# A two-layer decoder trunk: input arrays transposed ahead of the launch, and a new order of the opening

## The diff under test

`x`, `mem` and `w_s` are handed to the device transposed, and five weight arrays are laid out by column tiles, so that a unit of 128x1024 lies in one block of memory, 4 KB a partition (512 bytes a piece before). The opening has no transposes on TensorE. `x` is loaded in five pieces, three of the first 512 tokens and two of the others, and ScalarE and VectorE split the pieces from SBUF. The first three weight units are split by ScalarE and VectorE too; GpSimd begins with the fourth, after the third piece of x. The first pair's units come as keys, values, queries, and TensorE projects them in this order, the values whole, ahead of the queries. In the second half of x the last two splits stand around the first logits. In layer 1, `w_s` is masked by GpSimd as before and split directly, without the 12 transposes. The turn of `mem` for layer 1 stays.

```diff
 def cols(w, c0):
-    return w[:, bass.ds(c0, P)].rearrange("(k p) c -> p k c", p=P)
+    return w[bass.ds(c0, P), :]
 def letters(p):
-    return "qkv" if p >= NMP else "kqv"
+    return "qkv" if p >= NMP else "kqv" if p else "kvq"
...
-        fills = [spread("turn", 0, 0, 0, (8,)), spread("q", 0, 1, 0, (8,)), spread("k", 1, 0, 1, (4, 4)),
+        fills = [spread("turn", 0, 0, 0, (8,)), spread("q", 0, 1, 0, (4, 4)), spread("k", 1, 0, 1, (4, 4)),
...
+def ready_at(what, g, h, k):
+    if (what, g, h) == ("k", 0, 0) and k % 4 == 0:
+        return gm[0]("xt_low", k // 4 + 1)
+    if (what, g) == ("q", 0) and (h, k) in [piece[:2] for piece in X_PIECES]:
+        return gi("xt_low", [piece[:2] for piece in X_PIECES].index((h, k)) + 1)
+    return None
...
# attention_act, layer 0
-            turn_act(act, gi, 7, bb=x_banks(7))
         for g, n in begin:
             exp_act(act, g, n)
-        v_act(act, 9 * L, 0)
+        if L == 0:
+            x_high_act(act, 4)
...
# attention_dve, layer 0, behind the first logits
-            for t in (6, 7):
-                turn_dve(dve, gi, t, bb=x_banks(t))
+            for i in (3, 4):
+                x_low_dve(dve, i)
...
+    X_PIECES = ((0, 0, 2), (0, 2, 5), (0, 5, 8), (1, 0, 4), (1, 4, 8))
+    def x_high_act(act, i):
+        act.wait_ge(sem(f"landed{i}"), 16)
+        nc.scalar.activation(x_piece(XTh, i), x_f32(i), ACT.Copy).then_inc(gi("xt_high"), 1)
+    def x_low_dve(dve, i):
+        dve.wait_ge(*gi("xt_high", i + 1))
+        nc.vector.tensor_tensor(x_piece(XTl, i), x_f32(i), x_piece(XTh, i).bitcast(F32),
+                                ALU.subtract).then_inc(gi("xt_low"), 1)
...
# v_high_act
+        if (g, h) == (0, 0):
+            act.wait_ge(*gi("xt_low", X_PARTS))
...
# layer 1
-            if n == 15:
-                turn_ws(pe)
...
# GpSimd
-        for u in range(U_OUT + 3):
+        pool.wait_ge(split_done, 3)
+        pool.wait_ge(*gi("xt_low", 3))
+        for u in range(3, U_OUT + 3):
...
# TensorE
+        proj_pe(pe, "k", 0, 0, 0, KT)
+        proj_pe(pe, "v", 0, 0, 0, KT)
+        proj_pe(pe, "q", 0, 0, 0, KT)
         pe.wait_ge(sem("const_landed"), 16)
-        for t in range(2):
-            pe.wait_ge(sem(f"landed{X_PARTS + t}"), 16)
-            turn_pe(pe, gm[0], t, columns(memraw[:, t, :]), bb=4)
-        turn_x(0)
...
-        proj_pe(pe, "v", 0, 0, 0, 3)
...
# ScalarE
+        block_high_act(act, 0)
         for t in range(2):
-            turn_act(act, gm[0], t, bb=4, high=memTh)
-        for t in range(2):
-            turn_act(act, gi, t, bb=x_banks(t))
+            mem_high_act(act, t)
+        for u in (1, 2):
+            block_high_act(act, u)
         k_act(act, 0, 0)
-        for t in range(2, 6):
-            turn_act(act, gi, t, bb=x_banks(t))
+        x_high_act(act, 0)
+        v_act(act, 0, 0)
+        for i in (1, 2):
+            x_high_act(act, i)
         q_act(act, 0, 0)
-        turn_act(act, gi, 6, bb=x_banks(6))
+        x_high_act(act, 3)
...
# VectorE
+        clear_queries()
+        block_low_dve(dve, 0)
         for t in range(2):
-            turn_dve(dve, gm[0], t, bb=4, high=memTh, low=memTl)
+            mem_low_dve(dve, t)
+        for u in (1, 2):
+            block_low_dve(dve, u)
         k_dve(dve, 0, 0)
+        x_low_dve(dve, 0)
+        for i in (1, 2):
+            x_low_dve(dve, i)
...
+for n in ("a_w_in", "b_w_in", "w_mem_kv", "w_gate", "w_up"):
+    arrays[n] = by_column_tiles(inputs[n])
+arrays["xT"] = np.ascontiguousarray(inputs["x"][0].T)
+arrays["memT"] = np.ascontiguousarray(inputs["mem"][0].T)
+arrays["wsT"] = np.ascontiguousarray(np.transpose(inputs["sgu_w_s"][0], (2, 0, 1)))
```

More of the change, by code:

```diff
@@ L124, in build @@
     memraw = at("memraw", [P, 2, D], F32, A_MV + 16 * KB)
+    xs = [at(f"xs{h}", [P, KT, 512], F32, off) for h, off in enumerate((A_X, A_XR + 16 * KB))]
     class Buf0:
@@ L631, in proj_pe @@
                 pe.wait_ge(*evacuated(*bank_user(what, g, h)))
-            if (what, g, h) == ("q", 0, 1):
-                pe.wait_ge(*gi("xt_low", NT))
             if (what, g, h) == ("q", 8, 1):
@@ L636, in proj_pe @@
         for k in range(k0, k1):
+            if ready_at(what, g, h, k):
+                pe.wait_ge(*ready_at(what, g, h, k))
             wh, wl = wtile(slot_of(u), k)
@@ L771, in attention_pe @@
             proj_pe(pe, "v", 9, 0, 0, KT)
-        else:
-            proj_pe(pe, "v", 0, 0, 3, KT)
         for j in range(len(seq) + 4):
@@ L902, in attention_act @@
         begin, soon, early, late = leads(L)
-        if L == 0:
-            turn_act(act, gi, 7, bb=x_banks(7))
         for g, n in begin:
             exp_act(act, g, n)
-        v_act(act, 9 * L, 0)
+        if L == 0:
+            x_high_act(act, 4)
+        if L == 1:
+            v_act(act, 9, 0)
         for j in range(len(seq) + 1):
@@ new lines, in build, with x_piece, x_f32 @@
+    X_PARTS = len(X_PIECES)
+    def x_piece(x, i):
+        h, k0, k1 = X_PIECES[i]
+        return x[:, k0:k1, 512 * h:512 * h + 512]
+    def x_f32(i):
+        h, k0, k1 = X_PIECES[i]
+        return xs[h][:, k0:k1, :]
+    def x_high_act(act, i):
[5 more added lines that the diff above has]
+                                ALU.subtract).then_inc(gi("xt_low"), 1)
@@ new lines, in mem_f32, with mem_high_act, mem_low_dve @@
+    def mem_f32(t):
+        return memraw[:, t, :].rearrange("p (k c) -> p k c", c=M)
+    def mem_high_act(act, t):
+        act.wait_ge(sem(f"landed{X_PARTS + t}"), 16)
+        nc.scalar.activation(memTh[:, 4 * t:4 * t + 4, :], mem_f32(t), ACT.Copy).then_inc(gm[0]("xt_high"), 1)
+    def mem_low_dve(dve, t):
+        dve.wait_ge(*gm[0]("xt_high", t + 1))
+        nc.vector.tensor_tensor(memTl[:, 4 * t:4 * t + 4, :], mem_f32(t), memTh[:, 4 * t:4 * t + 4, :].bitcast(F32),
+                                ALU.subtract).then_inc(gm[0]("xt_low"), 1)
@@ new lines, in memory_turn_pe, with memory_high_act @@
+    def memory_turn_pe(pe, t):
+        if t == 0:
+            for i in range(X_PARTS, X_PARTS + 2):
+                pe.wait_ge(sem(f"landed{i}"), 64)
+            pe.wait_ge(*gf[0]("gated", 4 * NCONV + 2))
+        else:
+            pe.wait_ge(*gf[0]("added", UNITS_OF_FFN - 2 + gf[0].credit))
+        turn_pe(pe, gm[1], t, columns(memraw[:, 1 - t, :]), bb=1 + t)
+    def memory_high_act(act, t):
+        act.wait_ge(*gm[1]("xt_turned", t + 1))
+        nc.scalar.activation(memTh[:, :, t * P:(t + 1) * P], turned(t, KT, 1 + t), ACT.Copy
+                             ).then_inc(gm[1]("xt_high"), 1)
@@ new lines, in memory_low_dve, with block_high_act, block_low_dve @@
+    def memory_low_dve(dve, t):
+        dve.wait_ge(*gm[1]("xt_high", t + 1))
+        nc.vector.tensor_tensor(memTl[:, :, t * P:(t + 1) * P], turned(t, KT, 1 + t),
+                                memTh[:, :, t * P:(t + 1) * P].bitcast(F32), ALU.subtract).then_inc(gm[1]("xt_low"), 1)
+    def block_high_act(act, u):
+        act.wait_ge(raw_landed[u % RS], 16 * (u // RS + 1))
+        nc.scalar.activation(Wh[:, slot_of(u), :], raw[:, u % RS, :], ACT.Copy).then_inc(high_done, 1)
+    def block_low_dve(dve, u):
+        dve.wait_ge(high_done, u + 1)
+        nc.vector.tensor_tensor(Wl[:, slot_of(u), :], raw[:, u % RS, :], Wh[:, slot_of(u), :].bitcast(F32),
+                                ALU.subtract).then_inc(split_done, 1)
@@ L1370, in build @@
     gi = Names("in")
-    gm = [Names("memory", {"xt_turned": 2, "xt_high": 2, "xt_low": 2}, L) for L in range(2)]
+    gm = [Names("memory", {"xt_high": 2, "xt_low": 2}, L) for L in range(2)]
     go = [Names("out", OUT, L) for L in range(2)]
@@ L1483, in after_last @@
         if t == 5:
[L1484 to L1494, removed]
+            memory_turn_pe(nc.tensor, 0)
     def ffn_silu(act, L, c, i):
@@ L2875, in build @@
     MIX_AT = {4: (0, 1, 2, 3), 5: (4, 5), 6: (6, 7), 7: (8, 9), 8: (10, 11)}
[L2877 to L2882, removed]
     def sgu_pe(pe):
@@ L2938, in sgu_act @@
                 act.wait_ge(*at_("mixed", 40))
-                act.dma_start(wsraw[:, :, :], a["sgu_w_s"][0].rearrange("g t s -> t g s")).then_inc(sem("landed4"), 16)
+                act.dma_start(wsraw[:, :, :], a["wsT"]).then_inc(sem("landed4"), 16)
                 with nc.allow_non_contiguous_dma(reason="1536 biases, once"):
                     act.dma_start(bst[:, :], a["sgu_b_s"][0].rearrange("g t -> t g")).then_inc(gsg("bs_landed"), 16)
-            if n == 16:
-                act.wait_ge(*gsg("ws_turned", 1))
+            if n == 15:
+                act.wait_ge(*gsg("lower", 1))
                 act.wait_ge(*gf[0]("shifted", NT))
-                nc.scalar.activation(WSh[:, :, :], ps[:, 2048:2048 + NG * P].rearrange("p (g t) -> p g t", t=P),
-                                     ACT.Copy).then_inc(gsg("ws_high"), 1)
+                nc.scalar.activation(WSh[:, :, :], wsraw[:, :, :], ACT.Copy).then_inc(gsg("ws_high"), 1)
+            if n == 17:
+                act.wait_ge(*gsg("ws_low", 1))
```

(71 more changed lines are left out.)

## The computation

```python
for i in range(DEPTH):
    mk, mv = jnp.split(mem @ w_mem_kv[i], 2, axis=-1)
    if i % 2 == 0:
        q, k, v, qm = jnp.split(x @ a_w_in[j], [...], axis=-1)
        mix = dilated_attention(q, k, v)
    else:
        u, v, qm = jnp.split(x @ b_w_in[j], [...], axis=-1)
        mix = causal_chunk_sgu(gelu(u), gelu(v), sgu_ln_g[j], sgu_ln_b[j], sgu_w_s[j], sgu_b_s[j])
    mo = memory_attention(qm, mk, mv)
    x = layer_norm(DN_ALPHA * x + concat([mix, mo]) @ w_out[i], ...)
    f = (silu(x @ w_gate[i]) * (x @ w_up[i])) @ w_down[i]
    x = layer_norm(DN_ALPHA * x + f, ...)
```

## Baseline

| what | value |
|---|---|
| median of 3 runs (lowest to highest) | 2153.71 us (2152.91 to 2153.79) |
| span of the profiled execution | 2151.1 us |
| PE busy (share of the span) | 2121.9 us (99%) |
| DVE / ACT / POOL busy | 1374.5 (64%) / 974.2 (45%) / 1282.1 (60%) us |
| chain that ended last, PE's share | 92% |
| DMA, mean | 63 GB/s |

### One profiled run, no edit

One profiled execution on the slowest core, in us unless ns is written; L12 is line 12 of the kernel. 1 busy time (PEld: TensorE's weight loads), 2 busy tenths in 40 slices (PEclk: granted clock), 3 DMA queues, 4 the chain that ended last, 5 costly groups with the idle time before them and its releaser, 6 DMA issues.

```text
span 2151.1 us, 32242 instructions
## 1 busy us (share of the span) xinstructions
PE 2121.9 (99%) x10864; PEld 1804.3 (84%) x10864; DVE 1374.5 (64%) x2456; ACT 974.2 (45%) x1803; POOL 1282.1 (60%) x860
## 2 busy tenths in 40 slices
PE   8999999999999999999999999999999999999997
PEld 7888888878888888888888899988888888888885
DVE  5655555678875555656547746786965565555567
ACT  5655555654533433443324753345443343333323
POOL 5221223264598777777772793505698777777764
PEclk9999999999999999999999999999999999999998
DMA  5221111143012221111131313101022111121211
GB/s 180 71 56 45 52 57 60 35 147 99 20 60 59 59 59 49 58 51 52 44 98 50 94 45 89 70 20 40 25 69 64 54 49 58 54 59 59 59 59 79
DMA packets 167838, 134.74 MB, mean 63 GB/s; under 512 B 12720, under 2 KB 148528, under 8 KB 167728
## 3 DMA queue, kind: packets, MB, share of 16 engines
q1 hardware_dynamic: 151664, 116.93, 18.1%
q10 hardware_dynamic: 16064, 16.35, 2.6%
HBM read 124.88 MB, written 4.19 MB: 60 GB/s over the span
## 4 chain that ended last, share of the span: by engine, by line
PE 92%; DVE 4%; POOL 1%; issue 1%; ACT 1%; DMA 1%; ACTq 0%; SPq 0%; DVEq 0%; POOLq 0%
PE ps L368 27%; PE ps L370 27%; PE ps L369 27%; PE ps L724 3%; PE ps L711 2%; PE ps L752 2%; PE ps L753 1%; PE ps L712 1%; PE ps L1165 1%; POOL Rl L1887 1%; PE ps L1073 1%; DVE V L3031 1%; DMA XR<-in_x 0%; DVE T2l L1597 0%; PE ps L762 0%
## 5 line engine op out<-in xcount | busy, mean ns | idle before, releaser
L2092 DVE TENSOR_TENSOR XR<-XR,ps 128x512 f32<-128x512 f32 x504 | 338.9, 686 | 215.1 <-PE ps L370 215.0
L325 POOL TENSOR_TENSOR Wh<-raw,zcol 128x1024 fp32r<-128x1024 f32 x63 | 119.6, 1898 | 405.4 <-PE ps L370 338.3
L1887 POOL TENSOR_TENSOR Rl<-raw,Rh 128x512 fp32r<-128x512 f32 x216 | 285.9, 1325 | 121.9 <-ACT Rh L1731 119.3
L368 PE MATMUL ps<-XTh,Wh 128*128 128x512 f32 x608 | 248.6, 409 | 0.5 <-DVE bQl L935 0.4
L370 PE MATMUL ps<-XTh,Wl 128*128 128x512 f32 x608 | 238.3, 392 | 0.0
L369 PE MATMUL ps<-XTl,Wh 128*128 128x512 f32 x608 | 237.8, 391 | 0.0
L368 PE MATMUL ps<-XTh,Rh 128*128 128x512 f32 x576 | 224.2, 389 | 0.1
L370 PE MATMUL ps<-XTh,Rl 128*128 128x512 f32 x576 | 224.1, 389 | 0.0
L369 PE MATMUL ps<-XTl,Rh 128*128 128x512 f32 x576 | 224.1, 389 | 0.0
L1731 ACT ACTIVATE Rh<-raw 128x512 fp32r<-128x512 f32 x216 | 135.8, 630 | 164.2 <-PE ps L370 145.1
L1932 POOL TENSOR_TENSOR DRl<-rows,DRh 128x512 fp32r<-128x512 f32 x108 | 140.4, 1302 | 72.7 <-ACT DRh L1802 72.7
(11 more groups left out here) (351 smaller groups left out, 5676.8 us busy)
## 6 DMA issues: line engine op xcount, KB each, us to landing
raw<-in_w_up SPq DMA_DIRECT2D x44, 512.0 KB, 3.8
raw<-in_w_gate SPq DMA_DIRECT2D x72, 256.0 KB, 2.9
rows<-in_w_down SPq DMA_DIRECT2D x36, 512.0 KB, 3.6
raw<-in_a_w_in SPq DMA_DIRECT2D x19, 512.0 KB, 3.8
raw<-in_b_w_in SPq DMA_DIRECT2D x15, 512.0 KB, 3.8
B<-in_c_bias SPq DMA_DIRECT2D x12, 512.0 KB, 3.6
raw<-in_w_mem_kv SPq DMA_DIRECT2D x8, 512.0 KB, 3.8
raw<-in_w_out SPq DMA_DIRECT2D x8, 512.0 KB, 3.8
```

Of the source, the lines that this page charges most:

```text
L325: nc.gpsimd.tensor_tensor(high, raw[:, turn, :], zcol[:, 0:1].to_broadcast([P, UNIT]), ALU.add).then_inc(high_done, 1)
L368: nc.tensor.matmul(dst, wh, xh, start=first, stop=False, skip_group_check=onto)
L1887: nc.gpsimd.tensor_tensor(Rl[(w - 1) % 4][:, :], source(w), Rh[(w - 1) % 4][:, :].bitcast(F32), ALU.subtract).then_inc(gs[L]("low"), 1)
L2092: nc.vector.tensor_tensor(x, x, bank(4 + i), ALU.add).then_inc(gf[L]("added"), 1)
```

## Measured

The edit hardly moved the run time (+0.24%).

The changed kernel takes 2158.65 us, median of 9 runs (2158.0 to 2159.35), beside 2153.5 us for the kernel before (9 runs, 2152.58 to 2153.84): a ratio of 1.0024, 95% interval 1.0016 to 1.0033. It is 5 us slower.

The account below looks back on a forecast made before the run. TensorE was taken to bound the kernel, the first 40 us to decide. Queries 3 us sooner, some 2 lost again, about 1.5 gained by the second item, plus 1.5 from `w_s`: 3 us less, 2150.7 us (2146.0 to 2154.5).

Parts of the forecast that it names:

- The strongest way to a slower end: Opening: waits before first items grow to 8 us, TensorE partly at half clock; 5 us net, 2158.7 us; slower given 0.08.
- Outside the opening only work taken off TensorE counts, faster loads do not: From 100 to 2090 us: TensorE is busy 1983.61 of 1990 us, so faster weight loads cannot count.
- The transposes of `w_s`, 1.5 us less: Layer 1: dropping 12 transposes at 0.127 us each gives 1.5 us.
- Queries done at about 23 us, 3 us sooner: Opening: keys from 8 us, values to 15.5, queries to about 23, against 26.1 before.
- some 2 go back: Between first and second logits: late pieces of x occupy VectorE, no value projection fills the wait; some 2 of 3 us lost.
- The duration of the low parts: VectorE, opening: 1.2 us per 1024 columns, so 2.4 us for each of the two late pieces of x.
- 1.5 us gained: The second item's transposes, at 39.15 us before, would come with about 1.5 us gained.

## Afterwards

### Why the prediction was wrong

The prediction was 2150.7 us (2146.0 to 2154.5), 3 us faster; measured were 2158.65 us, 5 us slower. The strongest way to a slower end that it named (waits of 8 us because the late pieces of x hold up the logits, and half clock, at 2158.7 us) is in the main what happened; a slower end had been given a chance of 0.08. That its time is met to 0.1 us is in part luck: of the 7.5 us of waits measured, 4.3 are for the evacuation of queries, which it does not name.

**The main cause.** The changed kernel is 5 us slower because the splits of the second half of x (the last two of the five pieces) stand on the path. ScalarE takes the first of their high parts only after the queries are evacuated, that is, copied out of PSUM (from 27.31 us), VectorE takes both low parts ahead of the second pair's logits, and these two take 7.32 us, until 36.6 us. With both high parts and the first low part moved ahead of the query evacuation, and nothing else, the kernel took 1.0006 of the time before (2153.94 us), not 1.0024: 4 of the 5 us were back.

**Outside the opening only work taken off TensorE counts, faster loads do not: right.** From 100 to 2090 us TensorE is idle for 6.5 us, 6.4 before, although the new layouts take the DMA packets from 167838 to 55453 and a weight unit lands in 3.3 us, not 3.8.

**The transposes of `w_s`, 1.5 us less: right.** Between the end of layer 0 and the mixing stage of layer 1 the changed kernel gains 1.3 us (7.4 us behind at the first mark, 6.1 at the second), and the variants of its opening gain the same 1.3.

**Queries done at about 23 us, 3 us sooner: too early.** They end at 24.88, 1.2 us sooner. Keys started at 8.66 us, as estimated, but ran at a step of 0.21 us for 256 columns until 14 us, where the full clock takes 0.12; values ended at 16.9, not 15.5, and so the copy of the values, which stands on ScalarE between two pieces of x, came that much later. Before, the transposes of `mem` had been the slow ones (402 ns each, 275 for those of x), while x was still on its way.

**Of these 3 us "some 2 go back": the step that failed.** The prediction put the late low parts between the first and the second logits and saw that no filler was left there, but priced the wait at 2 us. Measured from the end of the queries to the point where TensorE turns the probabilities of the attention's third item, the changed kernel takes 24.0 us (24.88 to 48.84) and the kernel before 15.9 (26.11 to 42.01): 8 us go back. The prediction charged the late low parts at 2.4 us each against 1.2 for a tile before, as a difference of durations on VectorE. It did not follow the chain: query evacuation, then high part, then two low parts, then logits, with TensorE waiting for most of it. Over this stretch TensorE's idle time is 7.5 us (from the windows between 24.5 and 49 us), where it was nearly none; it works 10.4 us at half clock (granted clock 0.50 from 27.3 to 41 us), about 5.2 us more than at full clock; and it is spared 1.8 us of transposes and 2.9 us of value projection. 7.5 + 5.2 - 4.7 gives the 8 us. Of the 7.5 us of waits, 2.5 are for the evacuation of the first queries, 3.2 lie between the first scores and the second pair's, and 1.8 are for the evacuation of the second query half. With the late splits moved ahead the same stretch took 18.5 us: 5.3 us of waits, and 3.6 us of work with a granted clock of 0.53.

**The duration of the low parts: too small.** 2.4 us each were charged; they took 2.94 and 4.46, since GpSimd was splitting weights. With GpSimd held still there, both took 2.29 us, and the kernel came to 1.0015 (1.0006 to 1.0025), which the noise does not set apart from 1.0024. Before, the same subtraction had PSUM as one source and took 1.15 to 1.23 us for 1024 columns, whether GpSimd was splitting or not; the change moves the source to SBUF, and the prediction kept the old row for it. The Trainium skill says why in "SBUF — State Buffer", section "SBUF: two separate sides": a VectorE instruction with two SBUF inputs and a GpSimd instruction that reads SBUF share one pair of ports, which whoever starts first keeps for the whole instruction. The traces agree: GpSimd's 1.89 us became 3.95 when VectorE was first, by 0.18 us (with the late splits moved ahead), and its 2.36 became 4.30 between two low parts.

**The clock, and the values ahead of the queries.** Neither is the main cause. With 29 matmuls whose result nobody reads added in TensorE's waits the clock stayed at 1.00 and the time was 1.0022 of before; the stretch from the second pair's scores to the second item's transposes fell from 4.4 to 2.7 us, but the low parts ahead of it took 8.27 us, not 7.32, having come up behind GpSimd. So the half clock costs up to 1.7 us there by itself. With five of the eight value blocks put back behind the queries the gap there fell from 2.52 to 0.73 us and the time was 1.0022 too, since the scores behind the late splits did not move (37.2 us). Put back together with the late splits moved ahead, the kernel took 0.9996 (0.9987 to 1.0006), 2152.35 us. So the values as filler buy nothing measurable while the late splits hold the chain, and perhaps 2 us by the medians once they do not; the intervals, which overlap, don't show the latter.

Left open: what of the loss is sharing and what is order can't be split exactly, because the runs of one kernel spread by several us here (2153.5 to 2159.9 with GpSimd held); there the longer ones have the lower mean granted clock (0.997 at 2153.54 us, 0.994 at 2159.54).

Open, too, is why even the best variant, with both moves, came out only 0.9 us under the kernel before by the medians, and not the 3 forecast: at the end of layer 0 it is 1.8 us behind the kernel before, where the prediction had 1.5 us gained. Two things in its trace are candidates that no run takes away. One is the wait of 1.76 us for the evacuation of the second query half. It stands in the changed kernel and in every variant, and the kernel before has nothing like it (TensorE busy for 15.82 of 15.90 us from 26.1 to 42.0): the change puts the last four blocks of that projection behind the second item, where all eight had stood ahead of it, and the prediction has no term for this. The other is the last low part, which still takes 3.77 us there beside GpSimd.

### What to carry to other kernels

When TensorE loses work in a start-up, follow what the other engines must do next as a chain, in the order of their queues, and ask what each instruction stands behind; a difference of busy times does not price it. Work that is not needed yet (here the second half of x) goes into an engine's idle time before an evacuation, not between the evacuation and the next thing that TensorE waits for. And when a source moves from PSUM to SBUF, take its duration from a row with the same sources, and look at what GpSimd does at that moment.

### What the runs showed of the hardware

Two instructions, one on VectorE with two SBUF sources and one on GpSimd, did not slow each other by a share: they took turns. A subtraction of 2048 columns took 2.29 us with GpSimd still, 2.37 when it began 0.18 us ahead of GpSimd, and 2.94, 3.77 and 4.46 when GpSimd was ahead; of 1024 columns with PSUM as a source it took 1.15 to 1.23 us, beside GpSimd or not. By how much GpSimd was ahead counts too: two such subtractions took 7.32 us where its instruction had begun 1.10 us before them, and 8.27 where it had begun 0.20 us before.

The granted clock in the windows view reads 1.00 from 8 to 14 us of the changed kernel, though its matmuls step by 0.21 us for 256 columns there and by 0.12 behind. At the very start of a trace the steps tell the clock, not that column.

Filler keeps the clock up, and that shows in the time only where TensorE is what the chain waits for: 29 added matmuls kept the granted clock at 1.00 from 27 to 41 us, where it had been 0.50, and took 1.7 us off the stretch that ran over TensorE; the median fell by 0.9 us, which is within the noise.
